# The sample tile of a decoder trunk: rounded part and rest packed into one 128-column stationary tile, two products in place of three

### What does this kernel compute?

```python
def trunk(x, pos, ...):                      # called for the prompt and for the samples
    h = x
    for layer in range(DEPTH):
        a = rmsnorm(h, p['g_mix_pre'][layer])
        if layer < N_A:
            o, S = retention_mixer(a, p['w_in_a'][layer], p['w_out_a'][layer], ...)
        else:
            if layer == N_A:
                k_sh, v_sh, logf_sh = shared_kv(h, p['g_kv'], p['w_kv_shared'], p['b_f'])
            o = fox_mixer(a, p['w_in_b'][j], p['w_out_b'][j], ...)
        h = h + rmsnorm(o, p['g_mix_post'][layer])
        f, buf = conv_ffn(rmsnorm(h, p['g_ffn_pre'][layer]), p['w_ffn_up'][layer], p['conv_w'][layer],
                          p['conv_b'][layer], p['w_ffn_down'][layer], conv_state[layer])
        h = h + rmsnorm(f, p['g_ffn_post'][layer])
...
def conv_ffn(a, w_up, cw, cb, w_down, buf):
    u = a @ w_up
    ...
    y = (jax.nn.gelu(gate, approximate=True) * val) @ w_down
```

### What was edited?

The stationary tile of the ninth token tile holds hi in its first 64 columns and lo in the other 64. One product with the weights' hi then gives hi·hi in PSUM rows 0 to 63 and lo·hi in rows 64 to 127; a second, with the weights' lo, gives hi·lo in the upper rows and, besides, lo·lo in the lower. After the products ACT copies the lower rows into on-chip memory and DVE adds them to the upper rows in PSUM. `Rows.lo` (not shown below) and `mix_out` write the packed columns with an added DVE copy; `ffn_up` writes them with an added 64-column subtraction, and `ffn_down` no longer loads the ninth tile's lo part, and loads its hi part as two halves.

```diff
# project
+            def lower_rows(n):
+                act.wait_ge(w_used, n * KD + KD)
+                nc.scalar.activation(lower[:], g.ps[NS:P, bank(T1), :], ACT.Copy).then_inc(lower_out, 1)
...
+                    if packed:
+                        lower_rows(n)
+                        act.wait_ge(folded, n + 1)
                     act.wait_ge(w_used, n * KD + KD)
...
+            def fold(n):
+                dve.wait_ge(lower_out, n + 1)
+                o = g.ps[0:NS, bank(T1), :]
+                nc.vector.tensor_tensor(o, o, lower[:], ALU.add).then_inc(folded, 1)
...
-                        nc.tensor.matmul(o, al, w_hi[:, k], start=(k == 0), stop=False)
-                        nc.tensor.matmul(o, ah, w_hi[:, k], start=False, stop=False)
+                        if packed and t == T1:
+                            nc.tensor.matmul(o, ah, w_hi[:, k], start=(k == 0), stop=False)
+                        else:
+                            nc.tensor.matmul(o, al, w_hi[:, k], start=(k == 0), stop=False)
+                            nc.tensor.matmul(o, ah, w_hi[:, k], start=False, stop=False)
                         last = nc.tensor.matmul(o, ah, w_lo[:, k], start=False, stop=(k == KD - 1))
# mix_out
+                if packed(i):
+                    nc.scalar.activation(lower, product(i)[NS:P], ACT.Copy).then_inc(lower_out, 1)
+                    act.wait_ge(folded, 1)
                 nc.scalar.activation(square[:], product(i), ACT.Square, accum_out=stat[:, i, 0:1]).then_inc(o_sum, 1)
...
+                    if packed(i):
+                        dve.wait_ge(c_lo_part, j + 1)
+                        V.tensor_copy(c_hi[:, i % 2, j * HK:j * HK + HK, NS:],
+                                      c_lo[:, i % 2, j * HK:j * HK + HK, 0:NS].bitcast(F32)).then_inc(c_lo_done, 1)
...
+                if packed(i):
+                    dve.wait_ge(lower_out, 1)
+                    V.tensor_tensor(product(i)[0:NS], product(i)[0:NS], lower, ALU.add).then_inc(folded, 1)
# ffn_up
-                    nc.vector.tensor_tensor(y_parts[1][:, u], y[:], y_parts[0][:, u].bitcast(F32),
+                    nc.vector.tensor_tensor(y_parts[0][:, u, TOK:], y[:, SEQ:], y_parts[0][:, u, SEQ:TOK].bitcast(F32),
+                                            ALU.subtract)
+                    nc.vector.tensor_tensor(y_parts[1][:, u, 0:TOK], y[:], y_parts[0][:, u, 0:TOK].bitcast(F32),
                                             ALU.subtract).then_inc(y_lo_done, 1)
# ffn_down
+                if t == T1:
+                    for k0 in (0, KF // 2):
+                        sp.dma_start(y_hi[:, i % 2, k0:k0 + KF // 2].bitcast(F32), y_in[0][t][:, k0:k0 + KF // 2]).then_inc(
+                            y_loaded[i % 2], 16)
+                    return
...
+            def lower_rows(n, src):
+                nc.scalar.activation(lower[:], src[NS:P], ACT.Copy).then_inc(lower_out, 1)
+                act.wait_ge(folded, n + 1)
...
+            def fold(n, o):
+                dve.wait_ge(lower_out, n + 1)
+                V.tensor_tensor(o, o, lower[:], ALU.add).then_inc(folded, 1)
...
-                    nc.tensor.matmul(o, yl, w_hi[:, k], start=(k == 0), stop=False)
-                    nc.tensor.matmul(o, yh, w_hi[:, k], start=False, stop=False)
+                    if t == T1:
+                        nc.tensor.matmul(o, yh, w_hi[:, k], start=(k == 0), stop=False)
+                    else:
+                        nc.tensor.matmul(o, yl, w_hi[:, k], start=(k == 0), stop=False)
+                        nc.tensor.matmul(o, yh, w_hi[:, k], start=False, stop=False)
                     last = nc.tensor.matmul(o, yh, w_lo[:, k], start=False, stop=(k == KF - 1))
```

More of the change, by code:

```diff
@@ L223, in __init__ @@
         (self.post_in, self.pre_in, self.eps_set, self.o_sum, self.o_std, self.o_rstd, self.o_normed, self.h_done,
-         self.h_sum, self.h_std, self.h_rstd, self.n_done, self.turned, self.rows_hi_done, self.rows_lo_done) = (
+         self.h_sum, self.h_std, self.h_rstd, self.n_done, self.turned, self.rows_hi_done, self.rows_lo_done,
+         self.rows_lo_part) = (
              g.sem(name) for name in ("post_in pre_in eps_set o_sum o_std o_rstd o_normed h_done h_sum h_std h_rstd "
-                                      "n_done turned rows_hi_done rows_lo_done").split())
+                                      "n_done turned rows_hi_done rows_lo_done rows_lo_part").split())
         self.ahead = [(2, self.stat_o, self.norm_o)] * bool(residual) + \
@@ L341, in lo @@
                 self.a[0][:, 4 * j:4 * j + 4, t * P:t * P + P].bitcast(F32), ALU.subtract).then_inc(
-                    self.rows_lo_done, 1)
+                    self.rows_lo_part if t == PT else self.rows_lo_done, 1)
+            if t == PT:
+                dve.wait_ge(self.rows_lo_part, j + 1)
+                self.g.nc.vector.tensor_copy(
+                    self.a[0][:, 4 * j:4 * j + 4, TOK:ROWS],
+                    self.a[1][:, 4 * j:4 * j + 4, SEQ:TOK].bitcast(F32)).then_inc(self.rows_lo_done, 1)
     def turn(self, pe, t):
@@ L417, in project @@
     T1 = tiles - 1
+    packed = tiles == TILES
+    lower = g.sb("lower", [NS, NC]) if packed else None
+    lower_out, folded = g.sem("lower_out"), g.sem("folded")
     def bank(t):
@@ L513, in body @@
                         made.dve_step(dve, t)
+                if packed and not first(n):
+                    fold(n - 1)
             if made:
@@ L518, in _ @@
             repeat(dve, n_chunks, body)
+            if packed:
+                fold(n_chunks - 1)
         @block.tensor
@@ L608, in mix_out @@
     T = len(tiles)
+    lower = square[0:NS]
+    c_lo_part, lower_out, folded = (g.sem(n) for n in ("c_lo_part", "lower_out", "folded"))
+    packed = lambda i: tiles[i] == PT
     a_hi, a_lo = a
@@ L721, in lo_c @@
                                     c_hi[:, i % 2, j * HK:j * HK + HK].bitcast(F32), ALU.subtract).then_inc(
-                                        c_lo_done, 1)
+                                        c_lo_part if packed(i) else c_lo_done, 1)
+                    if packed(i):
+                        dve.wait_ge(c_lo_part, j + 1)
+                        V.tensor_copy(c_hi[:, i % 2, j * HK:j * HK + HK, NS:],
+                                      c_lo[:, i % 2, j * HK:j * HK + HK, 0:NS].bitcast(F32)).then_inc(c_lo_done, 1)
             def norm_o(i):
                 y = ys[:, i % 2]
+                if packed(i):
+                    dve.wait_ge(lower_out, 1)
+                    V.tensor_tensor(product(i)[0:NS], product(i)[0:NS], lower, ALU.add).then_inc(folded, 1)
                 dve.wait_ge(o_std, i + 1)
@@ L785, in multiply @@
                             pe.wait_ge(w_lo_done, n * KD + k + 1)
-                        nc.tensor.matmul(o, c_lo[:, i % 2, k], w_hi[:, n, k], start=(k == 0), stop=False)
-                        nc.tensor.matmul(o, c_hi[:, i % 2, k], w_hi[:, n, k], start=False, stop=False)
+                        if packed(i):
+                            nc.tensor.matmul(o, c_hi[:, i % 2, k], w_hi[:, n, k], start=(k == 0), stop=False)
+                        else:
+                            nc.tensor.matmul(o, c_lo[:, i % 2, k], w_hi[:, n, k], start=(k == 0), stop=False)
+                            nc.tensor.matmul(o, c_hi[:, i % 2, k], w_hi[:, n, k], start=False, stop=False)
                         last = nc.tensor.matmul(o, c_hi[:, i % 2, k], w_lo[:, n, k], start=False, stop=(k == KD - 1))
@@ L1517, in ffn_up @@
     cp = g.sb("cp", [P, 2, TOK])
-    y = g.sb("y", [P, ROWS])
+    y = g.sb("y", [P, TOK])
     y_parts = [g.sb(f"y_{n}", [P, U, ROWS], F32R) for n in ("hi", "lo")]
@@ L1581, in body @@
                     need(act, y_stored[u], 32 * i)
-                    nc.scalar.activation(y_parts[0][:, u], y[:], ACT.Copy).then_inc(y_hi_done, 1)
+                    nc.scalar.activation(y_parts[0][:, u, 0:TOK], y[:], ACT.Copy).then_inc(y_hi_done, 1)
             split(0, 0, 0)
@@ L1588, in _ @@
             nc.vector.memset(up[:, :, 0:CW - 1], 0.0).then_inc(zeroed, 1)
-            nc.vector.memset(y[:, TOK:], 0.0).then_inc(zeroed, 1)
+            nc.vector.memset(y_parts[1][:, :, TOK:].bitcast(F32), 0.0).then_inc(zeroed, 1)
             def split(f, u):
@@ L1620, in body @@
                     need(dve, y_lo_done, f)
-                    nc.vector.tensor_tensor(y[:, 0:TOK], cp[:, 0], cp[:, 1], ALU.mult).then_inc(y_done, 1)
+                    nc.vector.tensor_tensor(y[:], cp[:, 0], cp[:, 1], ALU.mult).then_inc(y_done, 1)
                     dve.wait_ge(y_hi_done, f + 1)
-                    nc.vector.tensor_tensor(y_parts[1][:, u], y[:], y_parts[0][:, u].bitcast(F32),
+                    nc.vector.tensor_tensor(y_parts[0][:, u, TOK:], y[:, SEQ:], y_parts[0][:, u, SEQ:TOK].bitcast(F32),
+                                            ALU.subtract)
+                    nc.vector.tensor_tensor(y_parts[1][:, u, 0:TOK], y[:], y_parts[0][:, u, 0:TOK].bitcast(F32),
```

(20 more changed lines are left out.)

### What did one profiled run look like?

One profiled execution on the slowest core, in us unless ns is written; L12 is line 12 of the kernel. 1 busy time (PEld: TensorE's weight loads), 2 busy tenths in 40 slices (PEclk: granted clock), 3 DMA queues, 4 the chain that ended last, 5 costly groups with the idle time before them and its releaser, 6 DMA issues. The chain is left out here.

```text
span 3455.4 us, 52136 instructions
## 1 busy us (share of the span) xinstructions
PE 3123.7 (90%) x19505; PEld 2598.7 (75%) x19505; DVE 1317.0 (38%) x2470; ACT 996.5 (29%) x2141; POOL 338.9 (10%) x719
## 2 busy tenths in 40 slices
PE   6998869899999799979897998997598999996999
PEld 4886658899999778868793444443388999996887
DVE  3202655455555402221323454443244454553022
ACT  4312443322322212122123443442332222222020
POOL 0010120011111100001000111112101111111000
PEclk9998769999999899989998999999899999998999
DMA  5223543323222367831219999899632232325575
GB/s 198 86 82 97 155 145 134 113 78 103 84 96 91 123 242 281 282 149 73 87 34 342 350 360 325 324 351 349 245 143 77 98 96 85 103 66 205 217 273 201
DMA packets 206649, 600.00 MB, mean 174 GB/s; under 512 B 40753, under 2 KB 71858, under 8 KB 188290
## 3 DMA queue, kind: packets, MB, share of 16 engines
q1 hardware_dynamic: 169194, 489.76, 38.9%
q0 software_dynamic: 29280, 83.40, 7.6%
q10 hardware_dynamic: 7992, 24.41, 1.8%
HBM read 487.88 MB, written 109.59 MB: 173 GB/s over the span
## 5 line engine op out<-in xcount | busy, mean ns | idle before, releaser
L1637 PE MATMUL ps<-a_lo,ffn_up_w_hi 128*128 128x364 f32 (+1 forms) x2112 | 467.8, 330 | 8.5 <-DVE ffn_up_w_lo L1594 8.5
L1637 PE MATMUL ps<-a_hi,ffn_up_w_hi 128*128 128x364 f32 (+1 forms) x2112 | 467.4, 330 | 0.0
L1637 PE MATMUL ps<-a_hi,ffn_up_w_lo 128*128 128x364 f32 (+1 forms) x2112 | 466.9, 330 | 0.0
L1637 PEld LDWEIGHTS ps<-a_lo,ffn_up_w_hi 128*128 128x128 f32 x2112 | 367.6, 188 | 9.3 <-DVE ffn_up_w_lo L1594 9.3
L1637 PEld LDWEIGHTS ps<-a_hi,ffn_up_w_hi 128*128 128x128 f32 x2112 | 367.8, 189 | 0.0
L1637 PEld LDWEIGHTS ps<-a_hi,ffn_up_w_lo 128*128 128x128 f32 x2112 | 367.5, 188 | 0.0
L1883 PE MATMUL ps<-ffn_down_w_hi,ffn_down_y_lo 128*128 128x512 f32 x792 | 312.8, 395 | 56.6 <-DMA ffn_down_y_lo<-y_lo 30.5
L1884 PE MATMUL ps<-ffn_down_w_hi,ffn_down_y_hi 128*128 128x512 f32 x792 | 311.0, 393 | 0.0
L1885 PE MATMUL ps<-ffn_down_w_lo,ffn_down_y_hi 128*128 128x512 f32 x792 | 310.9, 393 | 0.0
L1574 ACT ACTIVATE ffn_up_up<-ps 128x364 f32<-128x364 f32 (+1 forms) x264 | 101.2, 457 | 587.2 <-PE ps L1637 587.2
L540 PE MATMUL ps<-project_w_hi,a_lo 128*128 128x512 f32 x608 | 240.7, 396 | 21.7 <-DVE project_w_lo L509 19.7
(11 more groups left out here) (320 smaller groups left out, 4573.0 us busy)
## 6 DMA issues: line engine op xcount, KB each, us to landing
attend_b_kr<-in_cache_kt SPq DMA_DIRECT2D x256, 384.0 KB, 5.5
attend_b_vr<-in_cache_v SPq DMA_DIRECT2D x256, 384.0 KB, 6.2
ffn_down_y_hi<-y_hi SPq DMA_DIRECT2D x34, 1408.0 KB, 6.1
ffn_down_y_lo<-y_lo SPq DMA_DIRECT2D x34, 1408.0 KB, 10.4
w_raw<-in_w_up SPq DMA_DIRECT2D x44, 1024.0 KB, 7.5
y_hi<-ffn_up_y_hi POOLq DMA_DIRECT2D x44, 576.0 KB, 4.3
y_lo<-ffn_up_y_lo POOLq DMA_DIRECT2D x44, 576.0 KB, 8.2
w_raw<-in_w_down SPq DMA_DIRECT2D x44, 512.0 KB, 8.3
```

What stands on the lines that cost most here:

```text
L1637: last = nc.tensor.matmul(g.ps[:, 3 * x + j, 0:cn], w, m[:, k, c0:c0 + cn], start=(k == 0 and n == 0), stop=(k == KD - 1 and n == 2))
```

### What were the times without the change?

| | |
|---|---|
| time, median of 3 runs | 3455.02 us (3452.26 to 3461.92) |
| span of the profiled execution | 3455.4 us |
| PE busy | 3123.7 us, 90% of the span |
| DVE, ACT busy | 1317.0 us (38%), 996.5 us (29%) |
| DMA, mean over the span | 174 GB/s |
| DMA, 1337 to 1352 us and 1352 to 1460 us (`ffn_down` of layer 0) | 348 GB/s and 296 GB/s, PE without a gap in both |
| `ffn_down`: PE idle before L1883 | 56.6 us in all, 46.2 us of it two waits of 23.1 us at the stages' starts |
| `mix_out`: PE waits at L796 for the normed tile | 12.9 us in 2 waits, the longest 6.5 us |
| granted clock of TensorE, 1337 to 1460 us | 1.00 |

### What did the forecast say?

TensorE was taken to set the pace where the change acts: 41.7 us of products less 6, 6 and 4 us gives about 26 us saved, 3429 us, with 3415 to 3442 us 8 times in 10.

### Did it help?

About level: a run takes 0.34% less time than it did.

The changed kernel takes 3443.15 us (median of 7 runs, 3437.93 to 3453.34) against 3455.02 us (7 runs, 3452.26 to 3462.53): ratio 0.9966, 95% interval 0.9952 to 0.9981. It is 11.9 us faster where 26 us were forecast. The profiled execution has a span of 3441.5 us, 13.9 us less than the one of before.

The account below looks back on a forecast made before the run.

Parts of the forecast that it names:

- the count and the price of the products: Ninth token tile: 88 products dropped in ffn_down, 64 in project, 32 in mix_out, at 0.227 us each, worth 41.7 us.
- project: Project stages: 64 products dropped, 1.5 us a stage given back by the last tile's lower rows.
- the splits of the next weights: In project, splitting the next weights, 0.7 us a step on DVE, stays ahead of TensorE.
- the folds: Lower rows through ACT and DVE at stage tails: 6 us for four project and ffn_down stages, 6 us for two mix_out.
- the term of 4 us for the middle of ffn_down: Ninth tile shrinks from 15 to 10 us; 9.4 MB needs 375 GB/s against 348 seen; waits of 2 us each.
- the prediction's sentence on the other side: ffn_down's refill stall drops TensorE's clock, ninth tiles elsewhere outrun weight splits: 20 us given back, 3449 us; within 0.3%, chance 0.08.

### Why was the prediction wrong?

**Outcome and main cause.** The change is faster by 11.9 us (3443.15 against 3455.02 us) because TensorE does 184 products less, worth 41.7 us at 0.227 us each; its busy time fell by 42.8 us. Only 11.9 us reached the end, and 26 were forecast. The main cause of the difference is shown. Each ffn_down stage goes through the nine token tiles twice, for two halves of the output columns. In its middle the shorter ninth tile of the first half leaves DMA 24.9 us instead of 29.9 us for 9.4 MB, TensorE waits 3.7 and 3.3 us for the second tile of the next half, and restarts at the lower of its two clock levels. With 1.44 MB of that loaded one tile earlier, and nothing else changed in the kernel, it took 3428.6 us.

**Right: the count and the price of the products.** Forecast were 184 products less at 0.227 us. 88 went in ffn_down, 64 in project, 32 in mix_out. The ninth tile went from 14.96 to 9.97 us in ffn_down and from 10.98 to 7.36 us in mix_out.

**Right: project.** Forecast 14.5 us of products less 3 us of folds (the lower rows' copy by ScalarE and their add by VectorE), 11.5 us. The two stages became 7.2 and 2.9 us shorter, 10.1 us; the splits of the next weights did stay ahead of TensorE.

**Right, a little high: the folds.** Forecast 1.5 us a stage in project and ffn_down; in ffn_down 1.35 us was measured (copy 0.59 us, add 0.69 us, the rest hand-over). Forecast 3 us in mix_out; the tail grew by 2.37 us (13.74 to 16.11 us). mix_out's packing is worth 3.62 - 2.37 = 1.25 us a layer.

**Wrong: the term of 4 us for the middle of ffn_down.** The forecast named the mechanism, 9.4 MB in 25 us where 348 GB/s had been seen, but its term held a wait of 2 us a stage and nothing behind it. Measured were waits of 3.72 and 3.34 us, and 3.02 and 2.95 us more for the next tile, of which about 12 products started 0.427 us apart instead of 0.227: 13.0 us in all, 9 us over the term. The bytes alone came out as forecast: at the start of layer 0's wait 0.61 of the 9.44 MB was missing, 1.7 us at 356 GB/s. What was left out is the next tile's loads, which are issued as the wait begins and move beside the late one: 1.40 MB was moved in 3.72 us. The clock then doubled the price, which it does not behind every such wait: in two other runs a wait of 2.86 us there was followed by a granted clock of 1.00 and cost 3.15 us in all, one of 3.19 us by 0.50 and cost 6.34 us. The lower clock after a stall stood in the prediction's sentence on the other side, with "20 us more" and no place in the sum, while the trace of before had it already: early in the same stage, behind a wait of 3.74 us, products take 0.63 us in place of 0.39 from 1224.33 to 1227.3 us.

```profile
1222.67 0.50 PE L1883 MATMUL ps<-ffn_down_w_hi,ffn_down_y_lo 128*128 128x512 f32 x1 [3.74 <-DMA ffn_down_y_lo<-y_lo]
1224.33 0.63 PE L1883 MATMUL ps<-ffn_down_w_hi,ffn_down_y_lo 128*128 128x512 f32 x1
```

By the Trainium skill (TensorE: Matmul & The Clock Gate, "Wait — 56ns, not 53.3ns?") products of 512 columns start 426.7 ns apart while the array is cold and 215.7 ns once warm; the trace agrees with the first (1350.12 to 1350.55 us), and its own pace at the higher clock, 227 ns, is 5% slower than the second.

In the whole stages this reads as 1.9 and 2.5 us gained where 6.5 us each were forecast. Putting the first half's ninth tile back at three products left the time where it was (3442.71 us) and the two stages 0.3 to 4.7 us shorter together than in three kernels with it at two, so that tile's packing brought nothing that shows. Asking for the late tile ahead of two weight slots turned its wait into one of 5.0 and 6.2 us for the weights, with 3450.66 us for the kernel: in that order too the bytes came late. 348 GB/s was seen there before, and the window needed 375; 1.44 + 1.44 MB per tile and 3.67 MB of weights came at 329 GB/s from the first issue to the last landing.

**Missed: mix_out's first eight tiles.** The prediction took for granted that tiles whose code isn't touched keep their time. They took 113.5 and 111.5 us instead of 108.5 us: 5.0 and 3.0 us, more than the packing gives in that stage. In layer 0 this was so in all five profiles of kernels with project packed (113.5 to 116.9 us), one of them with mix_out's three products back (116.1 us), and in none of three without (107.8 to 108.5 us). In those five the first and the third store of h hold up the next loads, with 4.2 to 5.0 us instead of 2.7 us, and in the changed kernel TensorE waits 3.0 us behind the first of them instead of 1.3 us and restarts at the lower clock. Beside each of these ten stores, and beside none that took 2.6 to 2.8 us, the trace has a 16 KB packet of the instruction queue in the middle of the store's transfer: taking 40 products out of project moved these packets from 21.1 to 27.5 us after mix_out's first load, onto the store at 26.3 us. That they delay the stores is argued from these coincidences; no run moved them alone. Layer 1 shows no such split (108.3 to 111.5 us), so there it may be scatter.

**The sum again**, for the two profiled executions: 41.7 us of products, less 13.0 in ffn_down's middle, less 4.7 for mix_out's folds, about 5.6 for the other four (1.35 us measured in ffn_down, 1.5 us taken for project), 8 for mix_out's first eight tiles, leaves 10 us; measured 13.9 us between the spans. The other 4 us lie within the scatter of the stages that weren't touched, which moved 11 us together between the eight profiles.

### What carries over to other kernels?

Before shortening a stretch in which transfers are hidden, divide the bytes that must land by its end by its new length, and compare with the rate that the trace shows there: above it, the time saved comes back as a wait. Count the loads that are issued while the wait lasts as well, since they share the rate. Price such a wait with what stands behind it, as 3.7 us of wait cost 6.7 us here, and 2.9 us of wait 3.2 us. When an operand disappears from a tile, its buffer is free one tile earlier: use it to start a later load, as loading the late tile's lo part one tile early did for 14.5 us, more than the whole change had brought.

### What did the runs show that I had not expected?

- Two waits of TensorE of nearly the same length can differ in price by a factor of two. In the changed kernel the granted clock was 0.85 in a wait of 3.7 us, 0.59 from 1349.10 to 1356.00 us and 1.00 after that, 1.2 GHz and then 2.4 GHz: 3.0 us on top of the wait. A wait of 3.19 us in another run was followed by 5.69 us at 0.50, one of 2.86 us by 1.00 throughout.
- With DMA engines 0.94 to 0.99 busy the core took 356 to 393 GB/s in ffn_down's middle. By the Trainium skill (DMA: Bandwidth & Descriptors, "Bandwidth") 16 MB in one go were measured at 425 GB/s; single slices of 2.5 us at the start of the same stage reach 435 GB/s here, none of the stretches in its middle does.
- A stage's length can move by 5 to 8 us with a change in another stage. In mix_out of layer 0 stores of 0.5 MB landed 1.5 to 2.4 us later where a 16 KB packet of the instruction queue fell into them (a coincidence in all ten of them, not tested by a run). These packets stand about 256 matmuls and weight loads apart in the traces.
- Attention of layer 0, with the same code in all, took 177.7 to 191.1 us.
